# Paged decode attention with the query stationary, the pages moving in four column groups and one transfer per page

### Which function is being tuned?

```python
def mla_attend_paged(q_lat, q_rope, ckv, k_rope, pool_lat, pool_rope, page_table):
    past_lat = pool_lat[page_table].reshape(DB, -1, R)            # 8 x 2048 x 128
    past_rope = pool_rope[page_table].reshape(DB, -1, MLA_ROPE)   # 8 x 2048 x 32
    s_past = einsum('bqhr,bkr->bhqk', q_lat, past_lat) + einsum('bqhd,bkd->bhqk', q_rope, past_rope)
    s_new = einsum('bqhr,bkr->bhqk', q_lat, ckv) + einsum('bqhd,bkd->bhqk', q_rope, k_rope)
    p = softmax(concatenate([s_past, s_new], axis=-1), axis=-1)
    return einsum('bhqk,bkr->bqhr', p[..., :P], past_lat) + einsum('bhqk,bkr->bqhr', p[..., P:], ckv)
```

### What does the change do?

The query becomes the stationary operand and the pages move. `QL` holds the 8 heads of a sequence padded with zeros to 32 columns. `scores(b)` is four matmuls of 512 moving columns, one for each group of four pages, whose outputs go to the four groups of 32 partitions of one PSUM tile, and four matmuls of 32 rows for the rope keys, added onto them. So 2048 scores per head lie in 512 columns: partition 32g + head holds pages 4g to 4g + 3.

Each such row has its own maximum and sum: `row_max(b)` on DVE, `probs(b)` on ACT (exponent, with the sum) into `PB`, four transposes on PE (`probs_t(b)`), a copy by ACT into `PT` (`move_probs(b)`), 16 matmuls on PE (`weigh(b)`, four pages side by side in the four column groups), and `keep_sum(b)` on DVE into `O8`. The four groups of a sequence are joined at the end: `dm` in h = 4 brings the maxima and sums together, `db`, `ol` and `dy` follow in h = 5 to 7. `dn`, the new token's score, comes ahead of `scores(0)`. Steps of two sequences alternate: PE runs `probs_t(b)`, then `scores(b+1)` or other work, then `weigh(b)`.

A page arrives once, 128 KB with both layouts, into `KP0` or `KP1`; `KP1` lies over the `RAW` ring. The load of sequence b + 2 begins when `weigh(b)` is done: 16 transfers of SP per sequence instead of 48. The rope keys are gathered by Pool, four indirect transfers per sequence. The output projection's weights are loaded once `weigh(7)` is done (h = 3). `bmask` and most of `wk` leave the constant table (4456 columns become 3704), two small tables enter it.

```diff
-DECODE_TILES = [["ds6"], ["ds7", "dn", "dm"], ["db"], ["dd", "dp0", "dp1"], ["dp2"], ["dp3"], ["dp4", "dp5"],
-                ["dp6"], ["dp7", "dy"]]
+PROBS_T = {h: 4 + h for h in range(4)}
+SCORES = {h: 5 + h for h in range(3)}
+COMBINE = {4: "dm", 5: "db", 6: "ol", 7: "dy"}
...
-TILES += ["q8", "pq8", "ql", "ds0", "ds1"]
-TILES += ["rt0", "rt1", "rs0", "rs1", "kv", "ds2", "ro", "dk", "du", "do", "ds3"]
-TILES += ["gm0", "gm1", "gv0", "gv1", "ds4"]
-TILES += ["qr0", "pqr0", "qr1", "pqr1", "ds5", "v01", "v23"]
+TILES += ["q8", "pq8", "ql", "dn", "ds0"]
+TILES += ["rt0", "rt1", "rs0", "rs1", "dt0", "kv", "ds1", "ro", "dk", "dt1", "du", "do", "ds2"]
+TILES += ["gm0", "gm1", "dt2", "gv0", "gv1", "ds3"]
+TILES += ["qr0", "pqr0", "dt3", "qr1", "pqr1", "ds4", "v01", "v23"]
...
+        O8 = over("O8", [P, NB, P], at=gxb0)
...
-        KT = over("KT", [P, 2, N_PAGES * P])
+        PB = over("PB", [P, 512], at=wg0)
+        KP = [over("KP0", [P, N_PAGES, 2 * P]), over("KP1", [P, N_PAGES, 2 * P], at=raw0)]
...
-            def four_pages(l, phase, bp, s, j0):
-
-                at = bp * (2 * N_PAGES) + (s * N_PAGES + j0)
+            def four_pages(l, b, j0):
...
-                    row = l * N_PHYS + page
-                    sp.dma_start(KT[:, s, j * P:(j + 1) * P],
-                                 (katd, kav)[phase][bass.ds(row, 1), :, :].rearrange("a p n -> p (a n)"))\
-                        .then_inc(pages_in[s], 16)
-                    if phase == 0:
-                        g = 32 * (j % 4)
-                        sp.dma_start(RT[g:g + 32, s, (j // 4) * P:(j // 4 + 1) * P],
-                                     karp[bass.ds(row, 1), :, :].rearrange("a p n -> p (a n)"))\
-                            .then_inc(pages_in[s], 16)
...
+                    sp.dma_start(KP[b % 2][:, j, :],
+                                 kpd[bass.ds(l * N_PHYS + page, 1), :, :].rearrange("a p n -> p (a n)"))\
+                        .then_inc(pages_in[b % 2], 16)
...
-                for bp in range(NB // 2 - 1):
-                    pages(l, 0, bp + 1)
-                for bp in range(NB // 2):
-                    pages(l, 1, bp)
-                wait_full(sp, l, "dy")
-                settle(sp)
+                    if u < NRAW + 1 + N_PAGES // 4:
+                        four_pages(l, 0, 4 * (u - NRAW - 1))
+                for u in range(N_IN_U - 2, N_IN_U + 2):
+                    rings_split(sp, l, u)
+                    four_pages(l, 1, 4 * (u % NRAW))
+                for b in range(2, NB):
+                    wait_full(sp, l, f"dt{b - 2}")
+                    for j0 in range(0, N_PAGES, 4):
+                        four_pages(l, b, j0)
+                wait_full(sp, l, f"dt{NB - 1}")
...
+                def rope_keys(b):
+                    if b >= 2:
+                        wait_full(pool, l, f"ds{b - 2}")
+                    for jj in range(4):
+                        pool.indirect_dma_start(RT[:, b % 2, P * jj:P * jj + P], None, krd,
+                                                bass.IndirectOffsetOnAxis(KRI[:, l, 4 * b + jj:4 * b + jj + 1], 0))\
+                            .then_inc(kr_in[b % 2], 16)
+
+                pool.wait_ge(kri_ready, 1)
+                rope_keys(0)
+                rope_keys(1)
...
+                def probs(b):
+                    wait(act, "nmax_dec", l, b + 1)
+                    if b:
+                        wait(act, "probs_t", l, b)
+                    act.activation(PB[:, :], ps(f"ds{b}")[:, 0, :], ACT.Exp, bias=ST[:, b:b + 1],
+                                   accum_out=ST[:, NB + b:NB + b + 1]).then_inc(emptied(f"ds{b}"), 1)
+
+                def move_probs(b):
+                    wait(act, "probs_t", l, b + 1)
+                    if b:
+                        wait_full(act, l, f"dt{b - 1}")
+                    act.activation(PT[:, :], ps(f"dt{b}")[:, 0, :], ACT.Copy).then_inc(S["probs_moved"][0], 1)
+
...
+                def row_max(b):
 
                     wait_full(dve, l, f"ds{b}")
-                    dve.sem_inc(pages_used[b % 2], 1)
...
+                    V_.tensor_reduce(ST[:, b:b + 1], ps(f"ds{b}")[:, 0, :], AX, ALU.max, negate=True)\
+                        .then_inc(S["nmax_dec"][0], 1)
+
+                def keep_sum(b):
+
+                    wait_full(dve, l, f"dt{b}")
+                    V_.tensor_copy(O8[:, b, :], ps(f"dt{b}")[:, 1, 0:P]).then_inc(emptied(f"dt{b}"), 1)
...
                     V_.scalar_tensor_tensor(Z[:, 14 + c, :], XF[:, c, :], 1.0, Z[:, 14 + c, :], ALU.add, ALU.mult)\
                         .then_inc(S["gt_silu"][0], 1)
+                keep_sum(2)
+                row_max(3)
                 for c in range(2):
                     variance(l, f"gv{c}", 1.0)
                     deviation(l, 4 + c)
                     link(V_.scalar_tensor_tensor(Z[:, 8 + c, :], Z[:, 8 + c, :], par("gn", c, c + 1), RS[:, :], ALU.mult, ALU.mult))
                     V_.tensor_tensor(Z[:, 8 + c, :], Z[:, 8 + c, :], Z[:, 14 + c, :], ALU.mult).then_inc(S["ret_done"][0], 1)
...
+                    if h in SCORES:
+                        row_max(SCORES[h])
+                    if h in PROBS_T:
+                        keep_sum(PROBS_T[h])
+                    step = COMBINE.get(h)
+                    if step == "dm":
...
+                    elif step == "db":
+                def scores(b):
 
...
-                    for j in range(N_PAGES):
-                        o = j * MH
-                        if j % 4 == 0:
-                            mm(ps(name)[:, 0, o:o + 4 * MH], RT[:, s, P * (j // 4):P * (j // 4) + P],
-                               QRB[:, b, :, :].rearrange("p g h -> p (g h)"), start=True, stop=False)
-                        last = mm(ps(name)[:, 0, o:o + MH], KT[:, s, P * j:P * j + P], QL[:, b, :],
-                                  start=False, stop=j % 4 == 3)
+                    pe.wait_ge(pages_in[s], n * 16 * N_PAGES)
...
+                    for g in range(4):
+                        mm(ps(name)[32 * g:32 * g + 32, 0, :], QL[:, b, :], KP[s][:, 4 * g:4 * g + 4, 0:P], start=True, stop=False)
+                    pe.wait_ge(kr_in[s], n * 16 * 4)
+                    for g in range(4):
+                        r = slice(32 * g, 32 * g + 32)
+                        last = mm(ps(name)[r, 0, :], QRB[r, b, :], RT[r, s, :], start=False, stop=True)
                     last.then_inc(full(name), 1)
 
-                per_layer = 16 * (3 * N_PAGES) * (NB // 2)
-                page_scores(0)
-                page_scores(1)
+                def probs_t(b):
+
+                    wait_tile(pe, l, f"dt{b}")
+                    wait_emptied(pe, l, f"ds{b}")
+                    for jj in range(4):
+                        last = nc.tensor.transpose(ps(f"dt{b}")[:, 0, P * jj:P * jj + P], PB[:, P * jj:P * jj + P], const("ident"))
+                    last.then_inc(S["probs_t"][0], 1)
+
+                def weigh(b):
+
+                    wait(pe, "probs_moved", l, b + 1)
+                    for jj in range(4):
+                        for g in range(4):
+                            r = slice(32 * g, 32 * g + 32)
+                            last = mm(ps(f"dt{b}")[r, 1, 0:P], PT[:, P * jj + 32 * g:P * jj + 32 * g + 32],
+                                      KP[b % 2][:, 4 * g + jj, P:2 * P], start=(jj == 0), stop=(jj == 3))
+                    last.then_inc(full(f"dt{b}"), 1)
+
+                scores(0)
...
+                    if h in PROBS_T:
+                        probs_t(PROBS_T[h])
+                    if h in SCORES:
+                        scores(SCORES[h])
+                    if h in PROBS_T:
+                        weigh(PROBS_T[h])
...
+                    elif step == "ol":
+                        tile(l, "ol")
+                        wait(pe, "w32_ready", l, 1)
+                        wait_emptied(pe, l, "db")
+                        wait_emptied(pe, l, f"dt{NB - 1}")
+                        mm(ps("ol")[:, 0, 0:64], C8[:, :], WN[:, :, :].rearrange("p b h -> p (b h)"), start=True, stop=False)
+                        for b in range(NB):
+                            last = mm(ps("ol")[:, 0, MH * b:MH * b + MH], O8[:, b, :], WS[:, b, :], start=False, stop=b == NB - 1)
+                        last.then_inc(full("ol"), 1)
+                    elif step == "dy":
+                        tile(l, "dy")
+                        wait_emptied(pe, l, "ol")
+                        for i in range(MH):
+                            last = mm(ps("dy")[half(i), 0, NB * (i // 2):NB * (i // 2) + NB], UV[:, HD * i:HD * i + HD],
+                                      OL[:, :, i], start=True, stop=True)
```

More of the change, by code:

```diff
@@ L241, in build @@
         pages_in = [sem(f"pages_in{i}") for i in range(2)]
-        pages_used = [sem(f"pages_used{i}") for i in range(2)]
+        kr_in = [sem(f"kr_in{i}") for i in range(2)]
+        kri_ready = sem("kri_ready")
```

(42 more changed lines are left out.)

317 lines of the change are left out of this document (148 added, 169 removed).

### What did one profiled run look like?

The page is one execution under the profiler, slowest core; times in us unless marked ns, Lnnn a source line. Parts: engine busy times, 40 slices in busy tenths (PEclk is TensorE's granted clock), DMA queues, the critical chain, the costliest instruction groups (busy, mean ns, idle before and its releaser), DMA issues. The chain is left out here.

```text
span 1705.2 us, 28473 instructions
## 1 busy us (share of the span) xinstructions
PE 1538.7 (90%) x11052; PEld 1390.7 (82%) x11052; DVE 882.7 (52%) x1454; ACT 518.4 (30%) x768; POOL 24.4 (1%) x49
## 2 busy tenths in 40 slices
PE   4988798778999999999999888878898999999993
PEld 4988475446999999999998876545598999999993
DVE  4584142433566643666665713343346666356664
ACT  3341013332343322333424201232324333233341
POOL 1000000000000000000000000000000000000001
PEclk9996567889999999999999855778999999999996
DMA  7410223123323223222362022212232232333231
GB/s 277 118 56 24 76 59 85 39 71 102 97 75 95 80 87 112 87 87 77 104 205 76 15 66 62 72 52 75 75 112 70 92 100 75 97 102 89 71 93 50
DMA packets 119463, 147.36 MB, mean 86 GB/s; under 512 B 16609, under 2 KB 90626, under 8 KB 119202
## 3 DMA queue, kind: packets, MB, share of 16 engines
q1 hardware_dynamic: 116114, 133.54, 26.3%
q0 software_dynamic: 3216, 12.00, 1.9%
HBM read 141.24 MB, written 4.45 MB: 85 GB/s over the span
## 5 line engine op out<-in xcount | busy, mean ns | idle before, releaser
L1230 PE MATMUL PS<-XNH,WH 128*128 128x260 f32 x2176 | 443.9, 285 | 41.6 <-DVE WL L739 21.3
L1230 PE MATMUL PS<-XNH,WL 128*128 128x260 f32 x2176 | 441.3, 285 | 0.0
L1230 PE MATMUL PS<-XNL,WH 128*128 128x260 f32 x2176 | 440.6, 284 | 0.0
L1230 PEld LDWEIGHTS PS<-XNH,WH 128*128 128x128 f32 x2176 | 337.5, 189 | 45.8 <-issue 33.2
L452 ACT ACTIVATE WH<-RAW 128x1024 fp32r<-128x1024 f32 x200 | 211.5, 1057 | 475.9 <-PE PS L1230 401.8
L1230 PEld LDWEIGHTS PS<-XNH,WL 128*128 128x128 f32 x2176 | 337.1, 189 | 0.3
L1230 PEld LDWEIGHTS PS<-XNL,WH 128*128 128x128 f32 x2176 | 336.3, 189 | 0.4
L739 DVE TENSOR_TENSOR WL<-RAW,WH 128x1024 fp32r<-128x1024 f32 x200 | 244.7, 1223 | 169.8 <-ACT WH L452 169.0
L1230 PE MATMUL PS<-HL,WH 128*128 128x260 f32 x704 | 141.9, 283 | 0.0
L1230 PE MATMUL PS<-HH,WL 128*128 128x260 f32 x704 | 141.5, 282 | 0.0
L1230 PE MATMUL PS<-HH,WH 128*128 128x260 f32 x704 | 141.3, 282 | 0.0
(11 more groups left out here) (246 smaller groups left out, 1446.5 us busy)
## 6 DMA issues: line engine op xcount, KB each, us to landing
RAW<-in_units SPq DMA_DIRECT2D x134, 512.0 KB, 3.6
KT<-in_kat SPq DMA_DIRECT2D x256, 64.0 KB, 1.8
KT<-in_ka SPq DMA_DIRECT2D x256, 64.0 KB, 1.8
RAW<-in_units SPq DMA_DIRECT2D x32, 384.0 KB, 3.1
RAW<-in_units SPq DMA_DIRECT2D x32, 320.0 KB, 2.9
RT<-in_kar SPq DMA_DIRECT2D x256, 16.0 KB, 1.7
C<-in_const POOLq DMA_DIRECT2D x1, 2228.0 KB, 10.1
X<-in_x SPq DMA_DIRECT2D x8, 260.0 KB, 3.7
```

Of the source, the lines that this page charges most:

```text
L1230: last = mm(PS[i % 4][0:rows, hb, 0:HB], w, x(kk)[:, hb * HB:(hb + 1) * HB], start=(kk == 0 and s == 0), stop=(kk == total - 1 and s == 2))
```

### How long did it take before?

| | us |
|---|---|
| median of 3 runs | 1704.53 |
| lowest, highest | 1701.05, 1709.95 |
| the profiled execution | 1707.16 |
| its span in the trace | 1705.2 |
| PE busy | 1538.7 (90%) |
| DVE busy | 882.7 (52%) |
| ACT busy | 518.4 (30%) |

### What was predicted before the run?

PE was taken as the bound, busy 90% of the span, with 96 us of paged attention per layer. Retention -17.5 and head loop -28 gave -45.5 per layer, -91 for two, hence 1614 us, range 1575 to 1672.

### Faster or slower?

Run time went down by 6.8%.

The changed kernel takes **1589.18 us** (median of 4 runs, 1587.3 to 1591.36) against 1705.88 for the kernel before on the same chip: a ratio of 0.9316, 95% interval 0.9293 to 0.9339, 117 us less. The forecast was 1614, with a range of 1575 to 1672. So the direction holds and the size was too small: 116.7 us instead of 91.

A forecast was written before the change was run, and what follows sets the result against it.

The forecast's parts named there:

- the hole of 4.43 us: PE's idle stretch before `ds2` in layer 1's retention, counted within the 17 us by which `ro` would come earlier.
- The count of page scores: Per layer before: six sequences at half clock, 8.6 us each, 51.6; two in the head loop, about 9.
- Costs of the new work: Scores, transposes, weighted sum and shape changes per sequence: 4.0 us at full clock, 7.9 at half; 48 us per layer.
- rival 3: Column groups run one after another: scores 7.3 or 14.6 us, 1720 to 1800 us in all, slower; chance 0.05.
- the clock term, "I take 8": Retention: an earlier fast clock returns 8 us, of as much as 14 + 5 us in the remaining half-clock stretches.
- the old-clock walk: Layer 1's retention stepped through at the old clock: `ro` 17 us earlier, first q product 12 us earlier.
- rival 2: Retention clock 0.9 rather than 0.5 without page scores: -57 per layer, 1590 us; sign: clock above 0.8; chance 0.12.
- The new wait before `gv0`: Retention: DVE waits for `weigh(2)` and `scores(3)`, 6 to 7 us of PE; gain falls from -21 to -13.
- if all other waits stay: Head loop, layer 0: 44.5 us of page work replaced by 16 and the joining, 154.3 to 126 us, -28.
- The lower end of the forecast, -21: Head loop gains only 21 us if an uncovered round trip or late page costs 7, about 2 in four heads.
- Rivals 1, 3, 4 and 5: The fourth: Pool's gathers late, 1720 us, chance 0.03; the fifth: DVE's and ACT's chain eats the gain, 1695 to 1712, 0.04.
- rival 1: Only two groups overlap, or round trips are uncovered: scores 4 and 8 us, 1670 us in all; chance 0.19.

The follow-up runs named there:

- experiments 2 and 4: 2: earlier kernel, no page scores but one rope matmul per sequence, 1649.1 us; 4: changed kernel, each page in two 64 KB transfers, 1630.0 us.
- experiment 1: Changed kernel with the latent scores run over the whole array, one page group after another, instead of in four column groups: 1633.7 us.
- experiment 3: Earlier kernel without page scores but one rope matmul per sequence, and with a quarter of the first loads of sequences 2 to 7: 1593.5 us.
- experiment 6: Changed kernel with DVE and ACT work reordered around the group norm, the variance of `gv0` ahead of `keep_sum(2)`: 1579.5 us.
- experiment 5: Changed kernel, two runs: four matmuls added ahead of `o` in heads 3 to 6, 1595.6 us; half of sequence 6's pages not loaded, 1579.4 us.
- experiment 2b: Earlier kernel, as many page-score matmuls, but query stationary and 128 page columns moving, no column groups: 1681.4 us.

### Why was the prediction right or wrong?

- **What bounds the kernel: right, but one bound short.** PE's page work was on the path. That the loads stood right behind it was in sight: the hole of 4.43 us ended by nothing on an engine, and 32 transfers at 0.53 us are 17. The prediction counted the hole as gone without asking what ended it. It did no harm to the sum, since the change halves the loads as well; had only the scores been changed, it would have met the loads, as in experiments 2 and 4. The count of page scores was right in all and wrong in its parts: the eight batches took 57 us in layer 0 and 61 in layer 1, against 60.6, but the last two of the retention ran partly at full clock (4.4 to 6.9 us each, not 8.6) and the two of the head loop took 13.5 and 14.0 us, not 9.
- **Costs of the new work: right.** Forecast 4.0 us per sequence at full clock and 7.9 at half; measured 2.0 + 0.6 + 1.1 = 3.7 and 3.7 + 1.0 + 1.9 = 6.6. Four groups side by side was the step on which most hung (rival 3), and experiment 1 shows it.
- **Retention: the clock term, "I take 8", was mis-sized.** In layer 1 the old-clock walk had `ro` 17 us earlier; it came 23.8 earlier, and the end of `ro` 30.4. The clock was taken at 8 us of some 19; by rows `ro` alone gave 6.6, and from 921 on the windows show 0.82 to 1.00, but for 939 to 958 (`du`, `do`, the scores of sequence 2), where it is 0.50 to 0.61. All told the first q came 37 and 39 us earlier where the old-clock walk had 12. Of the 27 that layer 1 has beyond the walk, 7 lie ahead of `ro`, 7 in it and 13 behind it; by rows the sums of the group norm behind it went from 3.81 and 3.18 us to 2.62 and 1.99, the values (L1434) from 6.09 to 3.70. From `ql` to the first q the granted clock rose from 0.61 and 0.58 to 0.78 and 0.79, just under the 0.8 that was to be the sign of rival 2. The time is that rival's figure, 1590, met to a microsecond, yet by luck and not by its reason: it put the clock down to the absence of the page scores, and experiment 3 shows that their absence isn't enough for `ro`. And its head loop was 6.5 us per layer too good, its retention 9 too poor.
- **The new wait before `gv0`: right in place, near in size.** DVE stood still 1.97 and 1.56 us for PE, then the group norm's chain ran late, and PE waited 8.39 us for the queries. DVE timeline, layer 1, against the earlier trace rows:

```profile
964.96 0.29 DVE L980 COPY O<-PS 128x128 f32<-128x128 f32 x1 [1.97 <-PE PS L1407]
966.81 0.69 DVE L974 TENSOR_REDUCE ST<-PS 128x1 f32<-128x512 f32 x1 [1.56 <-PE PS L1390]
967.41 0.69 DVE L793 TENSOR_SCALAR RS<-PS 128x520 f32<-128x520 f32 x1
970.29 3.40 DVE L814 RECIPROCAL RS<-RS 128x520 f32<-128x520 f32 x1 [2.19 <-ACT RS L506]
```

  The forecast priced it at 6 to 8 us at half clock. At full clock the steps were half as long, and experiment 6 puts the whole at 5 to 6 us per layer. The sign that was named for it, 4 to 7 us on DVE, was missed by a little: 3.5.
- **Head loop: the failed step is "if all other waits stay".** PE's busy time in the head loop fell by 25.2 and 27.3 us, near the 28.5 that were counted, but its time without work rose by 3.7 and 5.7 us (31.3 and 28.2 became 35.0 and 33.9; the windows above). Two of the new waits are the 2.75 and 3.4 to 3.6 us. The load took what was forecast, 12 us (9.34 us of issue on SP, from 1008.06, landed by 1019.8). What was wrong was that it is wanted 15 to 20 us later: in h = 1, the one place that was named, PE stood still for it from 1016.2, 8 us after the start. That costs 6 to 8 us per layer with what follows (experiment 5). The lower end of the forecast, -21, had a late page and an uncovered round trip in it, and both came. Inside the busy time two things nearly cancel: more page scores left than was counted (13.5 and 14.0 us, not 9), and `o` got slower, by 6.2 us per layer:

```profile
L1531 PE MATMUL PS<-PTR,V 128*64 128x512 f32 (+3 forms) x128 | 43.1, 486 | 2.0 <-ACT PR L643 2.0
```

```profile
L1599 PE MATMUL PS<-PTR,V 128*64 128x512 f32 (+3 forms) x128 | 55.5, 594 | 7.6 <-ACT PR L689 5.9 <-ACT PTR L680 1.7
```

  The first line is of the kernel before, the second of the one after. The weighted sums had kept the clock up for `o` (experiment 5); the prediction took the slow stretches as they were and didn't see that the removed work was what ended them.
- **Rivals 1, 3, 4 and 5 fell.** The scores take 2.0 and 3.7 us, not the 4 and 8 of rival 1 or the 7 and more of rival 3. PE never waits ahead of L1390, where the rope keys are wanted. The constant table gave nothing: `ql` of layer 0 starts 0.8 us later. The 3 us more outside the two stages lie mostly behind the last output projection (463.4 us became 466.2), where the code is unchanged; their cause was not sought.

### What carries over to other kernels?

Where a small matrix meets a large one, move the large one and put the small one, padded, into column groups. In these runs the groups brought the time (3.60 to 1.04 us), and the wide moving operand brought the clock (experiment 2b). Before work is taken off PE, ask of each hole what ends it, since a load that was nearly late becomes the bound, and ask which neighbour the removed work had kept at full clock. Scores and loads had to become shorter together here: giving up the groups cost 45 us, giving up the one transfer per page 41, of a gain of 117.
